# An encoder with experts: three high-part buffers and ten raw places instead of four and nine

### Which function is being tuned?

```python
def _swiglu(h, w_gate_up, w_down):
    gu = h @ w_gate_up                      # 1024 x 7168
    g, u = gu[..., :D_FF], gu[..., D_FF:]
    return (jax.nn.silu(g) * u) @ w_down    # 3584 x 1024

def _moe(h, router, w_gate_up, w_down):
    logits = (h @ router).astype(jnp.float32)
    top_v, top_i = lax.top_k(logits, TOP_K)
    gates = jax.nn.softmax(top_v, axis=-1)
...
    for e in range(N_EXPERTS):
        y = y + gate_full[..., e:e + 1] * _swiglu(h, w_gate_up[e], w_down[e])
    return y

def reference(x, ...):
    for i in range(DEPTH):                  # DEPTH = 2
        hn = _rmsnorm(x, norm_mix[i])
...                                         # y: pooling (i = 0) or dilated attention (i = 1)
        x = x + y
        hn = _rmsnorm(x, norm_ffn[i])
...                                         # y: _swiglu (i = 0) or _moe (i = 1)
        x = x + y
    return _rmsnorm(x, norm_final)
```

### What was edited?

There are three buffers for high parts in place of four, and ten places for raw tiles in place of nine (twelve in place of eleven in the expert stage). `ahead(t)` splits tile t + 2 in place of t + 3, and the call that split tile 2 by itself at the start is gone on both engines.

```diff
-RAW = 9
-HI = 4
-CUT = 3
+RAW = 10
+HI = 3
+CUT = 2
 OVER_RAW = 7
 MORE = 2
...
             make_hi(act, 1)
             cut_x(0, 1)
-            make_hi(act, 2)
             load_const((C_POOL,))
...
             make_lo(dve, 1)
             cut_x(0, 1)
-            make_lo(dve, 2)
             dve.wait_ge(x_in_done[0], 64)
```

### What did one profiled run look like?

One profiled execution on the slowest core, in us unless ns is written; L12 is line 12 of the kernel. 1 busy time (PEld: TensorE's weight loads), 2 busy tenths in 40 slices (PEclk: granted clock), 3 DMA queues, 4 the chain that ended last, 5 costly groups with the idle time before them and its releaser, 6 DMA issues.

```text
span 1520.2 us, 19543 instructions
## 1 busy us (share of the span) xinstructions
PE 1481.3 (97%) x7678; PEld 1208.7 (80%) x7678; DVE 1158.3 (76%) x1021; ACT 991.1 (65%) x869; POOL 132.2 (9%) x137
## 2 busy tenths in 40 slices
PE   8999999999989999999999999999999999999996
PEld 6888888899969987888777788777888777888774
DVE  5555445454565456899899988899898999898997
ACT  5544434343453337777798777888776888776986
POOL 0000000006034314000000200000100000000000
PEclk9999999999999999999999999999999999999999
DMA  9655555567516653899999999999999999999996
GB/s 333 214 170 190 168 192 171 189 192 224 194 57 213 206 185 126 329 356 355 366 405 417 398 407 405 395 408 415 399 408 403 395 408 415 399 404 408 393 391 220
DMA packets 151056, 468.26 MB, mean 308 GB/s; under 512 B 9856, under 2 KB 15872, under 8 KB 138416
## 3 DMA queue, kind: packets, MB, share of 16 engines
q1 hardware_dynamic: 144784, 453.93, 79.8%
q0 software_dynamic: 2816, 9.96, 2.3%
q10 hardware_dynamic: 3360, 3.06, 0.7%
HBM read 459.55 MB, written 7.37 MB: 307 GB/s over the span
## 4 chain that ended last, share of the span: by engine, by line
PE 79%; DVE 13%; ACT 3%; DMA 1%; SPq 1%; issue 1%; DVEq 0%; ACTq 0%
DVE wlo L418 9%; PE bS L437 6%; PE bS L438 6%; PE bS L436 6%; PE bY L436 6%; PE bY L438 6%; PE bY L437 6%; PE bG L436 4%; PE bG L438 4%; PE bU L436 4%; PE bG L437 4%; PE bU L438 4%; PE bU L437 4%; DVE wlo_more L418 2%; ACT whi L412 2%
## 5 line engine op out<-in xcount | busy, mean ns | idle before, releaser
L418 DVE TENSOR_TENSOR wlo<-raw,whi 128x2048 fp32r<-128x2048 f32 x364 | 827.2, 2296 | 179.6 <-ACT whi L412 178.4
L412 ACT ACTIVATE whi<-raw 128x2048 fp32r<-128x2048 f32 x364 | 692.3, 1915 | 262.1 <-PE bS L438 118.2
L418 DVE TENSOR_TENSOR wlo_more<-raw_more,whi 128x2048 fp32r<-128x2048 f32 x60 | 136.4, 2288 | 10.7 <-ACT whi L412 10.6
L412 ACT ACTIVATE whi<-raw_more 128x2048 fp32r<-128x2048 f32 x60 | 114.5, 1914 | 28.0 <-DMA raw_more<-in_m_w_gate_up_dram 8.4
L1086 PE MATMUL bY<-whi,hTh 128*128 128x512 f32 x224 | 91.5, 408 | 6.9 <-DVE wlo L418 4.9
L436 PE MATMUL bY<-whi,hTh 128*128 128x512 f32 x224 | 89.8, 401 | 0.0
L437 PE MATMUL bY<-whi,hTl 128*128 128x512 f32 x224 | 89.1, 398 | 0.0
L437 PE MATMUL bS<-whi,eTl 128*128 128x512 f32 x192 | 76.4, 398 | 0.0
L436 PE MATMUL bS<-whi,eTh 128*128 128x512 f32 x192 | 76.4, 398 | 0.0
L1086 PE MATMUL bS<-whi,eTh 128*128 128x512 f32 x192 | 76.3, 398 | 0.0
L1087 PE MATMUL bY<-wlo,hTh 128*128 128x512 f32 x184 | 73.2, 398 | 0.0
(11 more groups left out here) (536 smaller groups left out, 3336.4 us busy)
## 6 DMA issues: line engine op xcount, KB each, us to landing
raw<-in_m_w_gate_up_dram SPq DMA_DIRECT2D x184, 1024.0 KB, 14.5
raw<-in_m_w_down_dram SPq DMA_DIRECT2D x90, 1024.0 KB, 14.4
raw_more<-in_m_w_gate_up_dram SPq DMA_DIRECT2D x40, 1024.0 KB, 14.6
raw<-in_b_w_in_dram SPq DMA_DIRECT2D x36, 1024.0 KB, 5.1
raw<-in_f_w_gate_up_dram SPq DMA_DIRECT2D x28, 1024.0 KB, 5.2
raw_more<-in_m_w_down_dram SPq DMA_DIRECT2D x20, 1024.0 KB, 14.2
raw<-in_f_w_down_dram SPq DMA_DIRECT2D x14, 1024.0 KB, 5.0
raw<-in_a_w_out_dram SPq DMA_DIRECT2D x4, 1024.0 KB, 16.8
```

The lines of the kernel that those rows point to most:

```text
L412: nc.scalar.activation(whi[:, h], raw_of(r), ACT.Copy).then_inc(hi_done, 1)
L418: nc.vector.tensor_tensor(wlo_of(r), raw_of(r), whi[:, h].bitcast(F32), ALU.subtract).then_inc(lo_done, 1)
```

### How long did it take before?

| | before |
|---|---|
| median of 3 (lowest, highest) | 1522.73 us (1520.2, 1609.3) |
| the profiled execution: its time, its span | 1522.17 us, 1520.2 us |
| TensorE busy | 1481.3 us (97%) |
| VectorE busy | 1158.3 us (76%) |
| ScalarE busy | 991.1 us (65%) |
| bytes moved by DMA | 468.26 MB, mean 308 GB/s |
| TensorE waits for a low part, in an expert of 64 tokens (L1086) | 10.2 us in 21 waits |
| mean granted TensorE clock | 0.998 |

### What did the forecast say?

TensorE was taken as the limit before 600 us, then TensorE, DMA engines and VectorE almost balanced. The terms were summed as +25 - 3 = +22, less some absorbed by the deeper load ring, about +18 us: 1541 us, range 1516 to 1576.

### Faster or slower?

New time over old: 1.0625, so slower.

| | before | after |
|---|---|---|
| median (lowest to highest) | 1523.36 us (1520.2 to 1609.3) | 1618.16 us (1614.6 to 1623.17) |
| the profiled execution: its time, its span | 1522.17 us, 1520.2 us | 1623.17 us, 1621.4 us |
| TensorE busy | 1481.3 us (97%) | 1510.4 us (93%) |
| VectorE, ScalarE busy | 1158.3, 991.1 us | 1163.2, 994.9 us |
| loads of `m_w_gate_up` into `raw`, issue to landing | 14.5 us | 7.8 us |

The changed kernel is slower by 6.25% (ratio 1.0625, 95% interval 1.0595 to 1.0655), about 95 us. One execution of before, the 1609.3 us, is left out of the ratio as disturbed.

A forecast was written before the change was run, and what follows sets the result against it.

The forecast's parts named there:

- the cover of the copies: Where ScalarE first waits for TensorE and copies a bank: next tile 4.8 us later, against two tiles of TensorE, 3.7 us.
- 1 us on each of about 16 such places: Small experts, where ScalarE waits for TensorE and copies a bank: 1 us lost at each place, +16 us.
- the lead as such: Experts of 64 tokens, where VectorE lives off its lead: one tile less gives up 2.3 us in each of four, +9 us.
- the tenth place: Expert stage: one more load outstanding or waiting gains only the one tile preloaded ahead of the stage, about -2.6 us.
- Nothing net in the large ones: Large experts: waits where ScalarE copies a bank cost nothing net there.
- +2 us at the seams of attention: Ahead of the experts: tiles of 24 matmuls, 5.4 us, hide nearly all of the loss; +2 us remains at attention's seams.
- the engines are already full: Expert stage: at 402 to 407 GB/s the DMA engines are full, so one more load gains only one preloaded tile.
- The rival with 1516 us: Loading alone sets the expert stage, short waits vanish in the queue, two more tiles in flight smooth it; no separate chance.

### Why was the prediction wrong?

The forecast was 1541 us with a range from 1516 to 1576; the kernel took 1618. The side was right, the size was off by a factor of five: 18 us were forecast, 95 measured. A time within 2% had been given 0.66, one slower by over 2% 0.32.

**The main cause** of the loss is the lead of two tiles instead of three, at places where ScalarE's program has a copy out of a bank (the place in which matmuls add up a result) ahead of a split that TensorE needs next. With the lead alone shortened, four high buffers and nine raw places kept, the kernel took 1624.8 us against 1522.3. With the first up copy of each pair of slabs moved behind the next split in the experts of 64 tokens, the changed kernel took 1586.5 us instead of 1618.2; with the lead alone shortened, moving that copy and the gate copy took the kernel from 1624.8 to 1567.0 us. Over three quarters of the loss (78.2 of 101.2 us by the profiled executions) lay in those four experts.

**The step that failed: the cover of the copies, "against two tiles of TensorE, 3.7 us", and with it "1 us on each of about 16 such places", +16 us.** The prediction named this mechanism: ScalarE waits for TensorE, copies a bank, and the next tile comes 4.8 us later, after the copy and both splits. These 4.8 us were exact: at one such place in the profile after, the copy begins at 1269.45 us and TensorE gets its tile at 1274.23. But the prediction set two tiles of TensorE against them. The bank is ready when the last tile of a group of eight, tile 7, has been used, and with the lead of two the program has then split up to tile 8. So one tile, 1.9 us, is left to cover 4.8 us, and TensorE stood 2.54 us. A lead of two, counted from the tile in use, is a lead of one when the wait is for the end of that tile. Two tiles of cover are what the kernel before has there, with 2.0 us of other matmuls besides, and its TensorE did not wait at this place. The 12 up copies alone made TensorE stand 28 us, 2.2 to 2.5 us each. Moving them behind the next split was worth 32 us in the changed kernel, 2.6 us at each of 12 places, and 42 us with four buffers, the clock's part among it; moving the gate copies as well was worth another 15.8 us. With these two moved, TensorE's longest waits in such an expert, 1.8 us and 1.7 us, stand behind two further copies that came ahead of a split.

**The sum.** Its terms were +9 us for the lead as such, +16 us at the copies, +2 us in attention and -2.6 us for the tenth place. They make +24, not the +22 that was written: the +2 us went missing. That is small beside the miss.

**The shorter lead as such, 2.3 us for each expert of 64 tokens, +9 us.** Not measured by itself. With both copies moved such an expert still took 105.2 us against 100.0, so this term and the places not moved are 5.2 us together, and the two waits just named are 3.6 of them.

**Three high buffers.** The prediction put them into the same places and gave them no term. Alone they cost 36 us (1558.4 against 1522.3 us, 108.5 us an expert of 64 tokens). On top of the shorter lead they cost nothing in the kernel's time (1619.1 us with three against 1624.8 with four, where the clock spent longer at its lower level). The costs of two limits on the same waits do not add.

**"Nothing net in the large ones".** The experts of 128 tokens took 123.8 against 122.4 us, and the first of them 141.4 against 137.4: +8.2 us. There a tile takes TensorE twelve matmuls instead of eight, so a tile of lead covers more, which is the likely reason. This was nearly right.

**"+2 us at the seams of attention" and nothing else ahead of the experts.** Measured +15.0 us, of which 9.3 in the first 20 tiles of attention. One split of VectorE stood behind the sums and statistics of layer 0. With a lead of three it was that of the third attention tile, with a lead of two that of the second, and TensorE stood for 5.3 us. With that split moved ahead, these 20 tiles took 143.5 instead of 150.8 us. A look at which tile each split call now makes would have shown it.

**The clock was left out of the sum.** The windows of the kernel before show it at 1.00, and a change that makes TensorE stand can take it down. In the profiled execution after, the clock record has six stretches at the lower level, 1.2 GHz, between the warm-up and the end, 37.5 us together; before there are none. The expert of 64 tokens that has 20.5 us of them took 125.9 us, two others with 3.4 us took 118.2, so a microsecond at the lower level cost about 7.7 / 17.1 = 0.45 us. With the lead alone shortened, such an expert with 13.7 us of them took 121.9 us and one with 3.4 us 117.3, again 0.45. By that the dips are some 17 us of the loss. This is an estimate from these experts.

**The tenth raw place, -2.6 us.** With nine places the changed kernel took 1619.1 us, with ten 1618.2: no effect that can be measured, and one of 2.6 us could not be told from the spread of the runs (1614.6 to 1623.2 us). That the place would not pay for the rest was right. Its reason, "the engines are already full", was read off a DMA share of 1.02, and that share can't say it: after the change it is 0.98 in an expert of 64 tokens in which only 368 GB/s are moved, against 405 GB/s at 1.02 before. The loads then landed 7.8 us after their issue instead of 14.5, and ScalarE, which waited 39.4 us for loads of expert weights before, had no such wait on record after: tiles lay landed while TensorE stood. The rival with 1516 us, loading alone as the limit and short waits lost in the queue, needed the same reading and did not come.

Of the load rate, the Trainium skill ("DMA: Bandwidth & Descriptors", Specifications) gives about 358 GB/s as the HBM limit of one core, half of the rate of a stack. The trace of this kernel, which runs on one core, does not agree: before the change it moves 404 and 405 GB/s through whole experts, and the measurement decides.

### What carries over to other kernels?

When a pipeline's lead is shortened, write down for each wait in the splitting engine's program which tile it has finished by then and which one it waits for; the cover is the difference, not the constant, and it is one tile less when the wait is for the end of a tile. A wait for a result that nobody needs soon belongs behind the work that the bottleneck needs next: moving two such lines gave back 57.8 of 102.5 us with the same memory. And a buffer added where tiles already lie waiting is worth nothing, so it should not be paid for with one on the path.

### What did the runs show of the hardware that was not expected?

- The clock of TensorE fell in several stretches of the experts of 64 tokens although the single waits were 2.5 us at the most. Five stretches at the lower level fell into those experts, each beginning in or within 1.6 us behind a wait of TensorE of 2.2 to 2.5 us; other waits of 2.2 us had none behind them. These are two windows of the kernel after, in experts of 64 tokens (start and end, length, busy us and count of TensorE, its weight loads, VectorE, ScalarE and GpSimd, the clock, the DMA share, GB/s):

```profile
780.00:790.00 10.00, 7.45 (x35) 6.36 (x34) 9.05 (x5) 6.66 (x6) 0.00 (x0) 0.83 1.02 408
...
1080.00:1090.00 10.00, 10.00 (x38) 8.94 (x38) 5.25 (x6) 4.58 (x4) 1.00 (x1) 0.50 0.67 257
```

  In the second TensorE is busy for all of the 10 us, at a clock of 0.50, so busy time hides it: the two splitting engines are busy for only 5.25 and 4.58 us, because they wait for a slow TensorE (ScalarE 4.3 us before one bank). The Trainium skill ("TensorE: Matmul & The Clock Gate", HAM oscillation) describes a clock that goes down again and again where bursts of matmuls are cut by waits, longer ones than here. The trace agrees that it goes down and up again, and shows it with single waits of 2.5 us at the most.
- The same kernel differs from one execution to the next along with these dips: the kernel after took 1614.6 us at a mean clock of 0.992 and 1623.17 us at 0.986. The means differ by some 20 us at the lower level, which at the 0.45 us estimated above would be 9 us; 8.6 were measured.
- A DMA share near 1 came with 368 GB/s in one expert and 405 in another. It is the time in which packets are in work, and it does not tell whether the engines could do more.
